# Which queue issues the stores of paired middle tiles: SyncE's or ScalarE's

## The chip, the core and the metric

One core of a Trainium2 chip runs the whole kernel. The metric is the device time of one execution in microseconds, the median of several runs. The engines are TensorE (PE in the rows, with PEld for its weight loads), VectorE (DVE), ScalarE (ACT), GpSimd (POOL) and SyncE (SP). "SPq" and "ACTq" are the rows in which SyncE's and ScalarE's sequencers issue DMAs.

## The reference

One step of a small decoder trunk with two layers, in float32, for 1024 prompt tokens and 8 sample tokens that share the weights (1032 columns in all). Layer 0 mixes the tokens with a convolution module, layer 1 with sliding-window attention; each is followed by a gated feed-forward part with a causal convolution over three tokens:

```
gu = h @ w_in
g, u = gu[..., :D_FF], gu[..., D_FF:]
gc = causal_dwconv(full, w_dw, b_dw)     # full: history rows, then g
x = x + (silu(gc) * u) @ w_down
```

D_MODEL is 1024 and D_FF is 2816. The change lies in this feed-forward part. Its product silu(gc) * u is called the middle here; it has 22 tiles of 128 rows by 1032 columns.

## The kernel before

Every float32 product is made of three matmul passes over a high part and a low part of weights and operands. So each weight quarter (128 x 512) and each operand is "split": ScalarE copies it into the high part, and VectorE or GpSimd subtracts that from the value to get the low part.

**Middle stage.** Of the 22 middle tiles of a layer the first two are made by plain matmuls. The other 20 (`f` from 2 to 21, or `e = f - 2` from 0 to 19) are made by a fast block scheme: the columns fall into two halves of 516, the weights into four quarters, and seven products (units 0 to 6) stand for eight. One tile takes seven times 24 matmuls, some 20 us. TensorE runs them in `products`; for each, it waits for the unit's split weights (`s_ul`), and for some of them for VectorE or ScalarE to have taken an earlier product out of PSUM. The third (`run(2)`) waits for `s_p1`: ScalarE's copy of the tile's first product.

ScalarE's order for a tile (in `ffn`, written out by hand): `unit_hi(f, 3)`, `copied(f, 0)` (L2106, the copy of the first product), `unit_hi(f, 4)`, `copied(f, 1)`, `unit_hi(f, 5)`, `copied(f, 2)`, `unit_hi(f, 6)`, `unit_hi(f + 1, 0)` (L2088 all of these copies), `gate_half` (L2095) and `silu_half` (L2101) of the first half, `unit_hi(f + 1, 1)` and `(f + 1, 2)`, then gate and silu of the second half. VectorE makes the gate's taps (L1527, L1529) between L2095 and L2101, and GpSimd makes the low part of each unit (L853) after ScalarE's copy.

**The pairs.** Each even tile and the odd one after it form a pair (10 per layer, `NPAIR`). The even tile lies in `EVEN` (X's tile 6, whose own content is kept in DRAM meanwhile), the odd one in `MM` (a tile of WK). VectorE's `pair_sums` (L1616 to L1620) makes differences of their halves in `T13` (X's tile 7), `T2M` (WK) and `EVEN`, and signals `s_tt` with the last one, L1620. For tiles `f - 1` with `f` even this runs early in tile `f`; for the last pair of a layer it runs in the first set of the down-projection, after that set's eighth product.

**The stores.** `store_pair` waits for `s_tt` and issues four DMAs to `mid_spill` in DRAM: `EVEN` and `T13` (from X, L575), `MM` (from WK, L575), 516 KB each, and `T2M` (from WK, 258 KB, L577). Their landing signals `s_pe`, `s_pts` and `s_ps`. VectorE waits for `s_pe` and `s_pts` in the even tile's second half, and for `s_ps` in the odd tile after, before it writes those buffers again.

SyncE runs them in its own list of loads: in each even step `e` it waits for weight sums and units, begins three weight quarters of the next tile (L543), then `store_pair`, then waits for the last unit of the tile (`s_ul`) and begins a further weight quarter of the tile after next (two DMAs, L543 or L557).

**The down-projection.** The stored pairs are loaded again as operands (`load_operands`, L588) in the layout of a second block scheme: ten sets of 14 block products (L2611), which VectorE adds into X (L1700). In the first set ScalarE splits operands (L2131) and weights (L2125), some of them for the second set. SyncE, in step `e = FA` (20), stores the last pair, waits until all `EVEN` and `T13` stores have landed (L645 is part of this step), and reloads X's tiles 6 and 7 (L646), for which VectorE waits before it adds the first product of the second set.

Of the kernel before, what the change touches and what calls it, by code (L numbers as in the profile page):

```python
# [18 lines left out]
T = SEQ + NS  # L19
# [20 lines left out]
ND = 2  # L40
NU = 7
FA = FT - ND
UA = NU * FA
NPAIR = FA // 2
# [101 lines left out]
def build(nc, a):  # L146
    ctx = ExitStack()
    with ctx:
# [14 lines left out]
        MD = nc.dram_tensor("mid_spill", (NPAIR, 7, P, HT), F32, kind="Internal").ap()  # L163
# [27 lines left out]
        WK = sb("WK", [P, 9, WKP])  # L191
# [119 lines left out]
        EVEN, T13, T2M = X[:, 6, 0:T], X[:, 7, 0:T], WK[:, 3, BANK:BANK + HT]  # L311
# [92 lines left out]
        s_tt = sem("pair_sums_ready")  # L404
# [114 lines left out]
        def _(sp):  # L519
            ready = Count()  # L520
            n = [0]
# [46 lines left out]
                sp.wait_ge(s_m, l * FT + f + 1)  # L568
                sp.dma_start(MDF[f], MM).then_inc(s_md, 16)

            def store_pair(l, j):

                sp.wait_ge(s_tt, l * NPAIR + j + 1)
                for at, src, signal in ((4, EVEN, s_pe), (2, T13, s_pts), (0, MM, s_ps)):
                    sp.dma_start(MD[j, at:at + 2].rearrange("o p n -> p o n"),  # L575
                                 src.rearrange("p (o n) -> p o n", o=2)).then_inc(signal, 16)
                sp.dma_start(MD[j, 6], T2M).then_inc(s_ps, 16)  # L577

            def load_operands(l, g, which):

                for i in which:
# [21 lines left out]
            def ffn(l):  # L603
                for f in range(ND):
                    load(halves(w_in[l], f * P), 0)
                    load(halves(w_in[l], f * P + F), 1)
                sp.wait_ge(s_w, ready.at(1))
                set_quarter(l, 0, 0)
                set_quarter(l, 0, 1)
                store_mid(l, 0)  # L610
                sp.wait_ge(s_w, ready.at())
                set_quarter(l, 0, 2)
                set_quarter(l, 0, 3)
                sp.wait_ge(s_sum, 2 if l == 0 else 4)
                set_quarter(l, 1, 3)
                sp.dma_start(XD[:, 6:8, :], X[:, 6:8, :]).then_inc(s_xst, 16)
                store_mid(l, 1)
                for e in range(LSETS):
                    sums, units, blocks = 4 * (l * LSETS + e), l * UL + NU * e, 14 * (l * NSET + e - FA)
                    if e < FA:  # L620
                        sp.wait_ge(s_us, sums + 3)
                        sp.wait_ge(s_ul, units + 1)
                        set_quarter(l, e + 1, 0)
                        set_quarter(l, e + 1, 2)
                        sp.wait_ge(s_us, sums + 4)
                        sp.wait_ge(s_ul, units + 4)
                        set_quarter(l, e + 1, 1)
                    else:
                        sp.wait_ge(s_us, sums + 3)
                        sp.wait_ge(s_ul, units + 2)  # L630
                        set_quarter(l, e + 1, 0)
                        set_quarter(l, e + 1, 2)
                        sp.wait_ge(s_us, sums + 4)
                        sp.wait_ge(s_ul, units + 1)
                        set_quarter(l, e + 1, 1)
                    if e == FA - 1:
                        sp.wait_ge(s_ud, (l + 1) * UA - 4)
                        load_operands(l, 0, range(4))
                    if e == FA:
                        load_operands(l, 1, range(4))  # L640
                    if 0 < e <= FA and e % 2 == 0:
                        store_pair(l, e // 2 - 1)
                    if e == FA:
                        sp.wait_ge(s_pe, 16 * NPAIR * (l + 1))
                        sp.wait_ge(s_pts, 16 * NPAIR * (l + 1))  # L645
                        sp.dma_start(X[:, 6:8, :], XD[:, 6:8, :]).then_inc(s_xld, 16)  # L646
                    elif e > FA:
                        g, h = (e - FA) // 2, (e - FA) % 2
                        if e == LSETS - 2:
                            load_first_mids(l)  # L650
                        elif h == 0:
                            load_operands(l, g + 1, range(4, 7))
                        elif e == FA + 1:
                            load_operands(l, 1, range(4, 7))
                        if h == 1 and g + 2 < NG:
                            for i in range(4):
                                sp.wait_ge(s_bd, blocks + max(PLACE[i, 0], PLACE[i, 1]) + 1)
                                load_operands(l, g + 2, (i,))
                    if e + 2 <= LSETS:
                        sp.wait_ge(s_ul, units + NU)  # L660
                        set_quarter(l, e + 2, 3)
                    if e == FA - 1:
                        sp.wait_ge(s_ud, (l + 1) * UA - 2)
                        load_operands(l, 0, range(4, 6))
                        sp.wait_ge(s_ud, (l + 1) * UA)
                        load_operands(l, 0, range(6, 7))
                for v in range(4, KT):
                    sp.wait_ge(s_ul, l * UL + UA + UB + v - 3)
                    down_quarter(l, v)
                if l == 0:  # L670
                    sp.wait_ge(s_bd, 14 * NSET)
                    sp.dma_start(WK[:, 7:9, 0:T], a["const_rope"].rearrange("p (a n) -> p a n", a=2)).then_inc(s_tab, 16)
                sp.wait_ge(s_ul, (l + 1) * UL)
# [1167 lines left out]
        def _(act):  # L1841
# [198 lines left out]
            def ffn(l):  # L2040
# [9 lines left out]
                def operand_sums(j):  # L2050
# [8 lines left out]
                    act.wait_ge(s_ts, ts.next())  # L2059
                    F_(T2H[:, j, :], T2F[:, j, :], ACT.Copy).then_inc(s_th, 1)  # L2060

                def last_operand_hi(j):

                    act.wait_ge(s_ts, ts.next())
                    F_(H[:, 0, 2 * j, HT:T], HF[:, 1, 2 * j, HT:T], ACT.Copy).then_inc(s_th, 1)
# [61 lines left out]
                def operand_hi(g, i):  # L2127

                    act.wait_ge(s_ml[i], 32 * (l * NG + g + 1))
                    for j in range(2):  # L2130
                        F_(operand(g, i, j, 0), operand(g, i, j, 1, True), ACT.Copy).then_inc(s_mh, mh.up())  # L2131
# [6 lines left out]
                def block_set(s):  # L2138

                    g, h = s // 2, s % 2  # L2140
                    if s == 0:
                        operand_hi(0, 3)
                        block_hi(0, 2)
                    block_hi(s, 3)
                    if s == 0:
                        operand_hi(0, 4)
                    elif s == 1:
                        operand_hi(1, 2)
                        operand_hi(1, 3)
                    elif h == 0 and g + 1 < NG:  # L2150
                        operand_hi(g + 1, 1)
                        operand_hi(g + 1, 2)
                    elif h == 1 and g + 1 < NG:
                        operand_hi(g + 1, 6)
                    block_hi(s, 4)
                    block_hi(s, 5)
                    if s == 0:
                        operand_hi(0, 5)
                    elif s == 1:
                        operand_hi(1, 4)  # L2160
                    elif h == 0 and g + 1 < NG:
                        operand_hi(g + 1, 3)
                    elif s + 1 == NSET:
                        first_mid_hi(0)
                        first_mid_hi(1)
                    block_hi(s, 6)
                    if s == 0:
                        operand_hi(0, 6)
                    if s + 1 < NSET:
                        block_hi(s + 1, 0)  # L2170
                        if s == 0:
                            operand_hi(1, 0)
                        block_hi(s + 1, 1)
                        if s == 0:
                            operand_hi(1, 1)
                        elif s == 1:
                            operand_hi(1, 5)
                            operand_hi(1, 6)
                        elif h == 0 and g + 1 < NG:
                            operand_hi(g + 1, 4)  # L2180
                        block_hi(s + 1, 2)
                        if h == 0 and 0 < g < NG - 1:
                            operand_hi(g + 1, 5)
                        elif h == 1 and g + 2 < NG:
                            operand_hi(g + 2, 0)
# [14 lines left out]
                for f in range(ND, FT):  # L2200
# [11 lines left out]
                    if f == ND:  # L2212
                        last_operand_hi(3)
                    unit_hi(f, 6)
                    if f + 1 < FT:
                        unit_hi(f + 1, 0)
                    else:
                        block_hi(0, 0)
# [752 lines left out]
```

## Time and profile before

| | us |
|---|---|
| median of 3 runs | 2330.38 |
| lowest, highest | 2329.63, 2334.66 |
| the profiled execution | 2333.13 |
| its span, first to last instruction | 2331.3 |

The profile shows one execution. Its page gives busy time per engine; other views of the same trace give the engines' busy time in chosen stretches, every instruction in order of time with the idle time before it and what ended that, and the waits grouped by who waited for whom. Times in such rows are microseconds from the span's start. The view of stages (rows 2) lists PE, PEld, DVE, ACT and POOL in that order, each with its count of instructions. A row of several like instructions in a sequence gives the first start, the time up to the last end, and their number.

### The profile page before, as it was taken

What the parts mean: (1) busy time and instruction counts of PE and PEld (TensorE: products, weight loads), DVE (VectorE), ACT (ScalarE), POOL (GpSimd) and SP (SyncE); (2) the same over time, 40 slices, a digit from 0 to 9 for tenths busy, and PEclk for the clock granted to TensorE, in tenths of its full rate; (3) what the DMA queues carried; (4) which work ended last, traced back from release to release, by engine and by line L of the source; (5) the groups of instructions that cost most, each with busy time, mean ns of one, the idle gap of its engine ahead of it and who ended that gap; (6) DMA issues with size and microseconds to landing.
All of it is one profiled execution on the core that took longest, in us unless ns stands there. A gap on an engine that the chain in (4) does not pass through costs nothing. (4 is left out here: it accounts for less than half of the span.)

```text
span 2331.3 us, 41546 instructions
## 1 busy us (share of the span) xinstructions
PE 2211.9 (95%) x16514; PEld 2152.6 (92%) x16514; DVE 1624.0 (70%) x2089; ACT 876.9 (38%) x1542; POOL 967.8 (42%) x639
## 2 busy tenths in 40 slices
PE   6999988999999999899999989899899999989997
PEld 6999987998999999899989967799899999989997
DVE  4755655378767677888664598737876776778875
ACT  5211115144444444443230078503444444443424
POOL 2235330324444444565434234333344444456551
PEclk9999996999999999999999989999999999999998
DMA  7323322212323223654322120011223232355422
GB/s 222 73 57 80 75 71 76 55 39 76 119 87 116 90 87 109 213 159 139 113 72 57 33 66 1 19 46 37 87 91 107 81 115 87 119 187 182 146 60 84
DMA packets 234416, 217.58 MB, mean 93 GB/s; under 512 B 19121, under 2 KB 192961, under 8 KB 233375
## 3 DMA queue, kind: packets, MB, share of 16 engines
q1 hardware_dynamic: 227051, 205.67, 29.4%
q10 hardware_dynamic: 7176, 9.27, 1.5%
q8 instruction: 132, 2.16, 0.4%
q14 instruction: 57, 0.47, 0.1%
HBM read 150.64 MB, written 53.54 MB: 88 GB/s over the span
## 5 line engine op out<-in xcount | busy, mean ns | idle before, releaser
L2507 PE MATMUL PS<-H,W 128*128 128x344 f32 x3312 | 536.6, 323 | 8.4 <-DVE H L1153 3.5
L2507 PEld LDWEIGHTS PS<-H,W 128*128 128x128 f32 x3312 | 528.7, 190 | 11.6 <-issue 6.2
L2551 PE MATMUL PS<-H,W 128*128 128x258 f32 x3840 | 477.0, 283 | 7.8 <-POOL W L853 4.5
L2551 PEld LDWEIGHTS PS<-H,W 128*128 128x128 f32 x3840 | 468.4, 189 | 8.9 <-DVE WK L1485 5.1
L853 POOL TENSOR_TENSOR W<-WF,W 128x512 fp32r<-128x512 f32 x180 | 256.2, 1433 | 410.1 <-DVE WK L1640 153.6
L2611 PE MATMUL PS<-OP,W 128*128 128x258 f32 x2784 | 343.0, 285 | 23.9 <-DVE X L1700 13.2
L2611 PEld LDWEIGHTS PS<-OP,W 128*128 128x128 f32 x2784 | 339.6, 191 | 26.3 <-issue 22.5
L853 POOL TENSOR_TENSOR W<-RAW,W 128x512 fp32r<-128x512 f32 x150 | 209.9, 1404 | 211.0 <-ACT W L2088 193.6
L822 POOL CAST W<-RAW 128x1024 fp32r<-128x1024 f32 x52 | 76.6, 1472 | 523.1 <-issue 236.8
L1700 DVE TENSOR_TENSOR X<-PS,X 128x516 f32<-128x516 f32 x280 | 191.9, 690 | 71.8 <-PE PS L2611 58.9
L2551 PE MATMUL PS<-TS,W 128*128 128x258 f32 x1920 | 237.3, 283 | 0.0
L2551 PEld LDWEIGHTS PS<-TS,W 128*128 128x128 f32 x1920 | 233.8, 189 | 0.0
L824 POOL TENSOR_TENSOR W<-RAW,W 128x1024 fp32r<-128x1024 f32 x52 | 143.8, 2766 | 4.2
L853 POOL TENSOR_TENSOR W<-WK,W 128x512 fp32r<-128x512 f32 x90 | 122.0, 1355 | 26.2 <-ACT W L2088 13.9
L2088 ACT ACTIVATE W<-WF 128x512 fp32r<-128x512 f32 x120 | 75.7, 631 | 126.1 <-DVE WF L1647 85.7
L2793 PE MATMUL PS<-PB,EB 128*128 128x256 f32 x864 | 110.5, 291 | 11.0 <-issue 7.8
L2793 PEld LDWEIGHTS PS<-PB,EB 128*128 128x128 f32 x864 | 109.4, 199 | 11.7 <-issue 8.3
L1527 DVE SCALAR_TENSOR_TENSOR WK<-WK,FPAR 128x516 f32<-128x516 f32 x80 | 61.8, 773 | 79.8 <-ACT WK L2095 79.8
L2551 PE MATMUL PS<-T3H,W 128*128 128x258 f32 x640 | 110.0, 284 | 3.4 <-ACT WK L2106 3.4
L2101 ACT ACTIVATE WK<-WK 128x516 f32<-128x516 f32 x80 | 50.9, 636 | 159.4 <-DVE WK L1476 93.4
L1551 DVE TENSOR_TENSOR PS<-PS,WK 128x516 f32<-128x516 f32 x40 | 28.1, 702 | 115.0 <-PE PS L2551 115.0
L965 POOL TENSOR_TENSOR PX<-PX,SMALL 128x1024 f32<-128x1024 f32 x32 | 60.6, 1894 | 103.2 <-DVE SMALL L1029 103.2
(292 smaller groups left out, 3360.1 us busy)
## 6 DMA issues: line engine op xcount, KB each, us to landing
RAW<-in_ffn_w_in SPq DMA_DIRECT2D x280, 128.0 KB, 2.9
OPF<-mid_spill SPq DMA_DIRECT2D x116, 258.0 KB, 4.3
mid_spill<-X SPq DMA_DIRECT2D x40, 516.0 KB, 3.9
RAW<-in_ffn_w_down SPq DMA_DIRECT2D x140, 128.0 KB, 2.9
RAW<-in_conv_w_pw SPq DMA_DIRECT2D x48, 256.0 KB, 4.2
mid_spill<-WK SPq DMA_DIRECT2D x20, 516.0 KB, 5.6
PB<-GS SPq DMA_DIRECT2D x128, 64.0 KB, 2.0
RAW<-in_attn_w_qkv SPq DMA_DIRECT2D x24, 256.0 KB, 3.9
```

Of the source, the lines that this page charges most:

```text
L822: nc.gpsimd.tensor_copy(W[:, slot, 0, :], RAW[:, slot, :]).then_inc(s_hi, hi.up())
L824: nc.gpsimd.tensor_tensor(W[:, slot, 1, :], RAW[:, slot, :], W[:, slot, 0, :].bitcast(F32), ALU.subtract).then_inc(s_w, ready.up())
L853: nc.gpsimd.tensor_tensor(unit(1, n), src, unit(0, n).bitcast(F32), ALU.subtract).then_inc(s_ul, 1)
L965: nc.gpsimd.tensor_tensor(PX[:, b], PX[:, b], SMALL[:, b, 6, :].unsqueeze(2).broadcast_to((P, GROUP, 2 * P)), ALU.mult).then_inc(s_pn, 1)
L1527: v.scalar_tensor_tensor(t, GB[:, 1 + lo:1 + hi], fpar(f, base + FR_W + 1), t, ALU.mult, ALU.add).then_inc(s_v, own.up())
L1700: v.tensor_tensor(xs, product(slot), xs, ALU.add).then_inc(s_br, 1)
L2088: F_(unit(0, n), src, ACT.Copy).then_inc(s_uh, 1)
L2101: F_(TT[:, lo:hi], TT[:, lo:hi], ACT.Silu).then_inc(s_silu, silu.up())
L2507: last = matmul(PS[:, 3 * side + c, 0:CH], W[:, slot, wp, k * P:(k + 1) * P], H[:, hp, k, c * CH:(c + 1) * CH], start=(k == 0 and q == 0), ...
L2551: last = matmul(PS[:, 2 * slot + c, 0:QC], unit(wp, w0)[:, j * P:(j + 1) * P], operand(hp, j)[:, c * QC:(c + 1) * QC], start=(opened and j ...
L2611: last = matmul(PS[:, 2 * slot + c, 0:QC], unit(wp, n)[:, (2 * j + x) * P:(2 * j + x + 1) * P], operand(g, i, j, hp)[:, c * QC:(c + 1) * Q ...
L2793: last = matmul(PS[:, 6 + g % 2, (g // 2) * SPP:(g // 2 + 1) * SPP], EB[:, g % 2, wp, NPH * (NLAG - 1 - j):NPH * (NLAG - j), :].rearrange( ...
```

## The change

`store_pair` is taken from SyncE's list and put, with the same wait and the same four DMAs, into ScalarE's. For pairs 0 to 8 of a layer it stands after `unit_hi(f, 6)` of each even tile `f` from 4 to 20; for the last pair, after the split of the seventh operand (`operand_hi(0, 6)`) in the first set of the down-projection. SyncE keeps its waits for the landing.

```
@@ SyncE @@
-            def store_pair(l, j):
-
-                sp.wait_ge(s_tt, l * NPAIR + j + 1)
-                for at, src, signal in ((4, EVEN, s_pe), (2, T13, s_pts), (0, MM, s_ps)):
-                    sp.dma_start(MD[j, at:at + 2].rearrange("o p n -> p o n"),
-                                 src.rearrange("p (o n) -> p o n", o=2)).then_inc(signal, 16)
-                sp.dma_start(MD[j, 6], T2M).then_inc(s_ps, 16)
-
...
                     if e == FA:
                         load_operands(l, 1, range(4))
-                    if 0 < e <= FA and e % 2 == 0:
-                        store_pair(l, e // 2 - 1)
                     if e == FA:
                         sp.wait_ge(s_pe, 16 * NPAIR * (l + 1))
@@ ScalarE @@
+                def store_pair(j):
+
+                    act.wait_ge(s_tt, l * NPAIR + j + 1)
+                    for at, src, signal in ((4, EVEN, s_pe), (2, T13, s_pts), (0, WK[:, 6, 0:T], s_ps)):
+                        act.dma_start(MD[j, at:at + 2].rearrange("o p n -> p o n"),
+                                      src.rearrange("p (o n) -> p o n", o=2)).then_inc(signal, 16)
+                    act.dma_start(MD[j, 6], T2M).then_inc(s_ps, 16)
+
...
                     block_hi(s, 6)
                     if s == 0:
                         operand_hi(0, 6)
+                        store_pair(NPAIR - 1)
                     if s + 1 < NSET:
                         block_hi(s + 1, 0)
...
                     unit_hi(f, 6)
+                    if f > ND and f % 2 == 0:
+                        store_pair((f - ND) // 2 - 1)
                     if f + 1 < FT:
                         unit_hi(f + 1, 0)
```

## Rows read from the trace of the kernel before

**Rows 1.** The page, part 1: busy time, share of the span, instructions of each engine.

```profile
PE 2211.9 (95%) x16514; PEld 2152.6 (92%) x16514; DVE 1624.0 (70%) x2089; ACT 876.9 (38%) x1542; POOL 967.8 (42%) x639
```

**Rows 2.** Stretch: length, busy time by engine, clock, DMA share, GB/s; middle, down-projection.

```profile
590.11:934.20 344.09, 344.09 (x2859) 344.09 (x2858) 242.48 (x356) 150.61 (x255) 158.95 (x120) 1.00 0.33 102
967.00:993.30 26.30, 20.89 (x168) 20.35 (x168) 21.26 (x30) 8.62 (x17) 13.33 (x9) 1.00 0.69 224
```

**Rows 3.** Order of time (start, length, instruction, idle before): VectorE, GpSimd, TensorE, first pair.

```profile
587.62 1.66 DVE L1620 TENSOR_TENSOR X<-WK 128x516 f32<-128x516 f32 x1
...
588.69 1.74 POOL L853 TENSOR_TENSOR W<-RAW,W 128x512 fp32r<-128x512 f32 x1
...
592.77 0.76 DVE L1527 SCALAR_TENSOR_TENSOR WK<-WK,FPAR 128x516 f32<-128x516 f32 x1 [0.96 <-ACT WK L2095]
...
601.68 5.93 PE L2551 MATMUL PS<-TS,W 128*128 128x258 f32 x48
```

**Rows 4.** Order of time, SyncE's queue, the first pair's stores and the loads after.

```profile
589.31 0.90 SPq L575 DMA_DIRECT2D mid_spill<-X  x2
590.25 0.88 SPq L575 DMA_DIRECT2D mid_spill<-WK  x1
591.17 1.24 SPq L577 DMA_DIRECT2D mid_spill<-WK  x1
592.45 2.58 SPq L543 DMA_DIRECT2D RAW<-in_ffn_w_in  x2
```

**Rows 5.** Order of time, ScalarE, the same stretch.

```profile
590.37 0.63 ACT L2088 ACTIVATE W<-RAW 128x512 fp32r<-128x512 f32 x1 [1.83 <-PE PS L2551]
591.85 0.82 ACT L2095 ACTIVATE WK<-WK,FPAR 128x516 f32<-128x516 f32 x1 [0.85 <-DVE WK L1554]
...
601.88 0.60 ACT L2106 ACTIVATE WK<-PS 128x516 f32<-128x516 f32 x1
```

**Rows 6.** Order of time, GpSimd and VectorE, where L853 and L1527 met.

```profile
1916.81 1.29 POOL L853 TENSOR_TENSOR W<-WK,W 128x512 fp32r<-128x512 f32 x1
1917.59 1.07 DVE L1527 SCALAR_TENSOR_TENSOR WK<-WK,FPAR 128x508 f32<-128x508 f32 x1 [1.06 <-ACT WK L2095]
```

**Rows 7.** Order of time, VectorE and ScalarE, one of the three other pairs.

```profile
1826.60 1.77 DVE L1620 TENSOR_TENSOR X<-WK 128x516 f32<-128x516 f32 x1
...
1829.82 0.82 ACT L2095 ACTIVATE WK<-WK,FPAR 128x516 f32<-128x516 f32 x1 [0.90 <-DVE WK L1554]
```

**Rows 8.** Order of time, convolution stage: DMA issues of ScalarE, then of SyncE.

```profile
171.54 2.44 ACTq L1982 DMA_DIRECT2D CONV<-CP  x4
...
177.52 2.64 ACTq L1982 DMA_DIRECT2D CONV<-CP  x4
...
177.27 11.23 SPq L684 DMA_DIRECT2D PB<-GS  x16
```

**Rows 9.** Order of time around layer 0's last pair: ScalarE, VectorE, GpSimd, TensorE.

```profile
960.97 0.63 ACT L2125 ACTIVATE W<-RAW 128x512 fp32r<-128x512 f32 x1 [1.17 <-DMA RAW<-in_ffn_w_down]
...
963.55 1.67 DVE L1620 TENSOR_TENSOR X<-WK 128x516 f32<-128x516 f32 x1
...
977.00 0.70 DVE L1700 TENSOR_TENSOR X<-PS,X 128x516 f32<-128x516 f32 x1 [3.65 <-DMA X<-x_spill]
...
967.57 3.52 POOL L853 TENSOR_TENSOR W<-RAW,W 128x512 fp32r<-128x512 f32 x2
...
967.13 8.90 PE L2611 MATMUL PS<-OP,W 128*128 128x258 f32 x72 [1.36 <-DVE X L1700]
977.85 1.67 PE L2611 MATMUL PS<-OP,W 128*128 128x258 f32 x12 [1.81 <-DVE X L1700]
981.47 4.54 PE L2611 MATMUL PS<-OP,W 128*128 128x258 f32 x36 [1.95 <-DVE X L1700]
```

**Rows 10.** Waits of SyncE's queue: us in total, times, longest us.

```profile
SPq L645 <- DMA mid_spill<-X: 4.1, 2, 2.8
```

**Rows 11.** Order of time, TensorE, the second set in layer 1.

```profile
2096.31 1.69 PE L2611 MATMUL PS<-OP,W 128*128 128x258 f32 x12 [1.98 <-DVE X L1700]
```

## The prediction

> **What bounds it.** I read the busy shares first, then one row per stage, then, for one middle tile, each engine's order of time. TensorE is busy 95% of the span and ScalarE 38% [rows 1], so the question is only where TensorE waits and what comes last there. The stretches with the stores show two cases [rows 2]. In the stage that makes the middle tiles TensorE's busy time equals the stretch, 344.09 of 344.09 us in layer 0, the clock granted in full: nothing can be gained there, only lost. Where the down-projection begins, TensorE is busy 20.89 of 26.30 us: what is stored, loaded back or split late there moves the end.
>
> Who issues the stores, and when? After the pair's last sum on VectorE (ends 589.28) [rows 3] SyncE issues four stores from 589.31 to 592.41, 3.10 us in all, and only then the next two weight loads [rows 4]. Two issues of the same size take 0.90 us, the third alone 0.88 and the half-sized fourth 1.24: they are held back by something that fills. ScalarE meanwhile is idle from 588.54, and its next copy (L2088) could not start before 590.37 in any case, since TensorE released it then [rows 5]. The stores' start is thus free for ScalarE; their length is not.
>
> **Middle stage, 18 pairs.** (Twenty pairs are stored; the last of each layer falls into the next part.) Nothing is added to the DMA traffic: 80 issues leave SyncE's queue and join ScalarE's. SyncE gains 3.1 us per pair and its two loads go out some 2 us sooner, but TensorE has no wait there to give back: worth nothing. VectorE waits for the stores' landing only when it next writes these buffers, in the second half of the tile or in the next tile, after more than the 3.1 us by which anything could shift: nothing either. No work for POOL's queue is added.
>
> The cost is what queues behind the stores on ScalarE. With an issue time S = 3.10 us ScalarE is free at 592.41 instead of idling until 590.37. Then come the copy (0.63) and the gate half (L2095), which starts near 593.04 rather than 591.85: 1.19 late, and VectorE's tap (L1527) with it, from 592.77 to 593.96. But POOL takes the copied weights up at once, near 593.1, and the two engines exclude each other: where the same tap met the same POOL operation, POOL ran 1916.81 to 1918.10 and the tap took 1.07 us instead of 0.76, ending 0.56 after POOL [rows 6]. So here POOL ends near 594.4, the tap near 595.0 instead of 593.53: some 1.5 us late.
>
> From there to the copy of the next tile's first product (L2106), ScalarE and VectorE release one another in turn without slack, so L2106 ends at 602.48 + 1.5 = 604.0 [rows 5]. TensorE needs it halfway through the 48 matmuls that begin at 601.68, at 604.6 [rows 3]. All of the delay is covered, 0.6 us remain, and a stall begins at S = 3.7 us. If that cover is gone, each further microsecond costs as much per pair. The delay doesn't carry over: TensorE is the one who releases ScalarE's copies in the tile after.
>
> Three of the 18 pairs are worse off. There VectorE's last sum ends at 1828.37 and the gate half starts 1.45 us later, not 2.57 later as in the others [rows 7]; that is 1.12 less room, so they stall from S = 2.6.
>
> What is S on ScalarE? The trace has no such store on it. Below: four issues at the pace of the first two, 1.8 us, which gains nothing. Above: the 3.10 of SyncE plus the whole 2.58 of the two loads that SyncE will now issue at the same time, 5.68 us [rows 4], which costs 15 x 2.0 + 3 x 3.1 = 39 us. The nearest row is the convolution stage, where both queues issue at once: ScalarE's four issues take 2.64 us beside SyncE's and 2.44 alone, while SyncE's sixteen take 11.23 [rows 8]. They cost one another 0.2 us. I take S = 3.3: 15 pairs stall by nothing, three by 0.7, **+2.1 us**.
>
> A page speaks against this. The Trainium skill (Perfetto Trace Analysis, "DMA Instruction — HWDGE (DVE, Sync)") says that the sequencers share one descriptor generator, locked for one at a time, and that the profiled time of an issue includes the wait for the lock. By that both loads could stand between ScalarE's stores, as in the first rival; the convolution rows bear it out only in small part, for sixteen issues beside eight cost 0.2 us per four.
>
> **The last pair of each layer.** Its sums end at 965.22, in the first set of the down-projection, and ScalarE, free from 959.80, will stand before that wait; behind it queue the weight copies and operand copies of set 1 [rows 9]. Now the copy for the first product of set 1 is done at 961.60, but POOL, busy elsewhere, takes it up at 967.57 and finishes two in 3.52 us. After: ScalarE free near 968.4, copy to 969.0, POOL done with the first near 970.8 and, behind two operand copies, with the second near 972.5, instead of 971.1. TensorE's row of 72 matmuls is two products of set 0 and four of set 1, 1.46 us each; the second of those four starts at 972.5 rather than 971.5, and the four end near 976.9 rather than 976.0. The next product waited until 977.85 anyway, for VectorE's add at 977.00, which waited 3.65 us for the reload of X's last tiles [rows 9]. The delay is covered, with 0.95 to spare.
>
> That reload is begun by SyncE once the X stores have landed. SyncE is no earlier for being rid of them: it issues them as soon as the sums are done, and so will ScalarE. It waited 4.1 us for their landing in both layers together, 2.8 in layer 0 [rows 10], so 1.3 in layer 1. The 1.5 between them I put down to operand loads still ahead in the same queue in layer 0; on a queue of their own the stores may land up to that much sooner. I take 1.2 us of it in layer 0 and none in layer 1: **-1.2 us**. Bounds: +1 if the copies are later still, and in the other direction the second rival.
>
> **Sum.** The profiled execution took 2333.13 us (span 2331.3, the rest around it): + 2.1 - 1.2 = 2334.0. It lies 2.75 above the median of the three runs, 2330.38, so the forecast for the median is 2331.3.
>
> **Rivals.** *Slower: the issue on ScalarE is longer than the cover.* Its place is the wait of TensorE for L2106 in the next tile; it decides from S = 3.7 us. SyncE's two loads become due when POOL ends the tile's last weight, at 590.43 [rows 3], about a microsecond into the stores; if each of the two stands before one of ScalarE's, at 11.23/16 = 0.70 each [rows 8], S = 4.5, the stall is 15 x 0.8 + 3 x 1.9 = 17.7 us, and the time 2330.4 + 17.7 - 1.2 = 2346.9. For it: the third and fourth store are already held back. Against: the 0.2 us of rows 8. From S = 3.8 on, the result is slower by over 0.2%.
>
> *Faster: the reload comes so early that TensorE's two waits of 1.81 and 1.95 us behind it go* (the first is 1.98 in layer 1) [rows 9, 11]. Since set 1's first products now end 0.9 later, at most 2.9 us per layer are left: 2330.4 - 5.8 = 2324.6. It needs landings over 2 us earlier in both layers, and rows 10 have only 1.3 to give in layer 1; the rest would have to come from the reload passing the two last stores, which now stand ahead of it in one queue. The Trainium skill (DMA: Bandwidth & Descriptors, "Queues, rings and completion order") says that each DMA engine takes turns between queues, which would let it; no row here shows a reload beside stores of another queue.
>
> **Numbers.** Within 0.2% (4.7 us; about what a measurement of this kernel can tell from no change): 0.66, the forecast, its own range 2326 to 2335. Slower: 0.27, since the room of 0.4 us above my S is less than my ignorance of it. Faster: 0.07. The range for 8 in 10 is 2326 to 2344: the upper end stands for S = 4.3 (15 x 0.6 + 3 x 1.7 = 14 us); beyond it and below 2326 I leave about one in ten each.
>
> **What would show it.** Right: four ScalarE-queue issues per pair summing to 3.1 to 3.6 us, right behind VectorE's last sum; the first gate half after them 1.2 to 1.7 us later against that sum than now; TensorE still busy through the whole middle stage but for three pairs; the reload within 1.5 us of its present place after the last sum. Wrong: a wait of TensorE for L2106 in every pair (S was over 3.7), a wait of TensorE for the split of set 1's first weights that lasts beyond the wait for the reload, or a wait of VectorE for the stores' landing in the middle stage.

## The result and the profile after

The changed kernel is slower: 2364.72 us median against 2332.52 for the kernel before (the three executions above and a fourth, 2336.18), ratio 1.0145, 95% interval 1.012 to 1.0171. The forecast was 2331.3, in a range that ended at 2344. The profiled execution took 2369.39 us, its span 2367.5, that is 36.2 more than the span before.

Part 1 of the page (busy time, share, instructions) answers to [rows 1]: the same instructions, TensorE a point lower.

```profile
PE 2229.3 (94%) x16514; PEld 2164.4 (91%) x16514; DVE 1633.2 (69%) x2089; ACT 874.4 (37%) x1542; POOL 968.4 (41%) x639
```

The stretches of the two middle stages, layer 0 and layer 1, and two short ones inside layer 0 (columns as in [rows 2]: length, busy time of PE, PEld, DVE, ACT, POOL, granted clock, DMA share, GB/s):

```profile
587.66:930.00 342.34, 331.38 (x2711) 329.72 (x2710) 237.62 (x338) 141.10 (x240) 152.85 (x113) 0.99 0.30 95
763.40:766.80 3.40, 3.40 (x17) 3.40 (x18) 2.38 (x4) 2.18 (x4) 2.22 (x2) 0.51 0.02 5
893.10:896.50 3.40, 3.40 (x18) 3.40 (x18) 2.31 (x4) 1.75 (x4) 2.52 (x2) 0.50 0.02 5
1724.90:2066.00 341.10, 330.87 (x2707) 329.20 (x2706) 236.06 (x338) 140.81 (x240) 151.92 (x113) 0.99 0.30 95
```

Where [rows 2] had TensorE busy in the whole stretch, 11.0 us are missing in layer 0 and 10.2 in layer 1 (each stretch ends ahead of its layer's last middle pair). There are also times at half clock (1.2 GHz), which the middle stage did not have before. TensorE's waits name the cause (us in total, times, longest), first in the kernel before, then in the changed one:

```profile
PE PS L2551 <- DVE PS L1563: 3.2, 2, 1.6
PE PS L2552 <- DVE PS L1553: 26.3, 21, 2.5
```

Of these 21, 18 (22.3 us) lie in the middle pairs, one in each pair; there the kernel before has none. L1553 is `upper_half` (L1563 before), a sum on VectorE that signals s_c22; run(6), the matmuls of a tile's last product, waits for it. In the kernel before it stood like this (order of time: start, length, instruction):

```profile
593.56 0.76 DVE L1529 SCALAR_TENSOR_TENSOR WK<-WK,FPAR 128x516 f32<-128x516 f32 x1
594.24 0.70 DVE L1563 TENSOR_TENSOR PS<-PS,WK 128x516 f32<-128x516 f32 x1
...
593.01 8.84 PE L2551 MATMUL PS<-H,W 128*128 128x258 f32 x72
```

The PE row is three products of 24 matmuls. A product takes 2.90 us (24 matmuls begin at 587.21, the next row at 590.11), so run(6) is due at 595.9. `upper_half` ends at 594.94, behind both taps: 1.0 us to spare, and no wait to be seen. Now the first pair of the changed kernel, ScalarE, VectorE and TensorE:

```profile
587.69 0.94 ACTq L2056 DMA_DIRECT2D mid_spill<-X  x2
588.66 0.90 ACTq L2056 DMA_DIRECT2D mid_spill<-WK  x1
589.58 1.35 ACTq L2058 DMA_DIRECT2D mid_spill<-WK  x1
591.03 0.63 ACT L2086 ACTIVATE W<-RAW 128x512 fp32r<-128x512 f32 x1 [4.12 <-issue]
591.57 0.81 ACT L2093 ACTIVATE WK<-WK,FPAR 128x516 f32<-128x516 f32 x1
...
592.48 1.11 DVE L1517 SCALAR_TENSOR_TENSOR WK<-WK,FPAR 128x516 f32<-128x516 f32 x1 [2.29 <-ACT WK L2093]
593.63 0.76 DVE L1519 SCALAR_TENSOR_TENSOR WK<-WK,FPAR 128x516 f32<-128x516 f32 x1
594.30 0.70 DVE L1553 TENSOR_TENSOR PS<-PS,WK 128x516 f32<-128x516 f32 x1
...
591.39 3.06 PE L2552 MATMUL PS<-H,W 128*128 128x258 f32 x24
595.05 6.04 PE L2552 MATMUL PS<-H,W 128*128 128x258 f32 x48 [0.61 <-DVE PS L1553]
```

Read it from the top (issuing does not count as busy, so the next row of ScalarE shows it as idle time): issues of 3.24 us, the weight copy (L2086) behind them, the gate half (L2093), the tap stretched to 1.11 as forecast, the second tap, `upper_half`, and only then run(6), 0.61 late. Against [rows 4, 5], the whole is what the prediction described; only the one who waits at its end is another.

The second pair is worse (VectorE, GpSimd, ScalarE, TensorE):

```profile
624.88 1.79 DVE L1607 TENSOR_TENSOR X<-WK,X 128x516 f32<-128x516 f32 x1
626.59 1.78 DVE L1608 TENSOR_TENSOR WK<-WK,X 128x516 f32<-128x516 f32 x1
628.40 1.78 DVE L1610 TENSOR_TENSOR X<-WK 128x516 f32<-128x516 f32 x1
...
624.27 3.55 POOL L843 TENSOR_TENSOR W<-WF,W 128x512 fp32r<-128x512 f32 x2 [1.46 <-ACT W L2086]
...
633.80 0.63 ACT L2086 ACTIVATE W<-RAW 128x512 fp32r<-128x512 f32 x1 [5.54 <-PE PS L2552]
...
637.81 6.04 PE L2552 MATMUL PS<-H,W 128*128 128x258 f32 x48 [2.01 <-DVE PS L1553]
```

Here each of VectorE's three sums met an operation of GpSimd (the two shown, and a third from 628.34) and took some 1.78 us; in the other pairs only the third does, with 1.68, and the first two take 0.68 each. Such pairs are called "slow sums" below. The sums, and so the stores, end 1.16 us later against TensorE: stall 2.01.

Over the 18 middle pairs one rule, read off from them, fits all stalls within 0.03 us: with d the time from the end of the last sum to the start of the weight copy behind the stores, **stall = d - 2.78 us, or d - 1.62 with slow sums**. The first pair: the sum ends at 587.66, d = 3.37, rule 0.59; the second: 630.18, d = 3.62, rule 2.00. Seven of 18 pairs have slow sums. The 18 stalls add up to 22.3 us. In four places, right behind stalls of 2 us, the granted clock is at half for 3.4 us, two of which are shown above. There a matmul begins every 0.21 us instead of every 0.12, which costs some 1.5 us each time, 5.9 in all. When the start of every matmul is compared with that of the same matmul in the trace of before, the middle stages lost 33.1 of the 36.2 us and the two boundaries between middle stage and down-projection 3.5 (there the clock stood at half for 20.5 us instead of 10.2; why was not tried); the rest is 0.4 sooner. Each stall costs a little more than its gap: a product's row reads 3.06 us long, but the next may begin 2.90 after it began, so the gap of 0.61 was a loss of 0.76 (591.39 + 2.90 = 594.29, begun 595.05). The second matmul behind it begins 0.22 us after the first, not 0.12, and loses another 0.10. For 18 stalls these two come to 4.8 us; 22.3 + 5.9 + 4.8 = 33.0 of the 33.1.

### The profile page after: what moved, and what is told of

Read it like the earlier page. It is cut to its first block and busy times, and to the rows that moved or that the text cites. A ratio compares the mean times of both kernels' runs of the same rounds, so it can differ in the third digit from the quotient of the medians.

```text
span 2367.5 us, 41546 instructions
## 1 busy us (share of the span) xinstructions
PE 2229.3 (94%) x16514; PEld 2164.4 (91%) x16514; DVE 1633.2 (69%) x2089; ACT 874.4 (37%) x1542; POOL 968.4 (41%) x639
## 5 line engine op out<-in xcount | busy, mean ns | idle before, releaser
L2552 PE MATMUL PS<-H,W 128*128 128x258 f32 x3840 | 488.9, 286 | 30.8 <-DVE PS L1553 26.3
L2612 PE MATMUL PS<-OP,W 128*128 128x258 f32 x2784 | 348.3, 287 | 21.2 <-DVE X L1690 9.3
L1517 DVE SCALAR_TENSOR_TENSOR WK<-WK,FPAR 128x516 f32<-128x516 f32 x80 | 68.0, 850 | 116.1 <-ACT WK L2093 116.1
L2086 ACT ACTIVATE W<-WF 128x512 fp32r<-128x512 f32 x120 | 75.7, 631 | 119.6 <-DVE WF L1637 83.0
L2086 ACT ACTIVATE W<-RAW 128x512 fp32r<-128x512 f32 x100 | 62.1, 623 | 118.7 <-PE PS L2552 71.0
```

Source lines behind the costliest of these rows:

```text
L1517: v.scalar_tensor_tensor(t, GB[:, 1 + lo:1 + hi], fpar(f, base + FR_W + 1), t, ALU.mult, ALU.add).then_inc(s_v, own.up())
L2086: F_(unit(0, n), src, ACT.Copy).then_inc(s_uh, 1)
L2552: last = matmul(PS[:, 2 * slot + c, 0:QC], unit(wp, w0)[:, j * P:(j + 1) * P], operand(hp, j)[:, c * QC:(c + 1) * QC], start=(opened and j ...
L2612: last = matmul(PS[:, 2 * slot + c, 0:QC], unit(wp, n)[:, (2 * j + x) * P:(2 * j + x + 1) * P], operand(g, i, j, hp)[:, c * QC:(c + 1) * Q ...
```

## Experiments

**Theory A**: the delay of ScalarE's gate half reaches TensorE through `upper_half`, and long stalls cost clock besides. **B**: the queue, its issues or the transfers cost it, wherever they stand. **C**: the predicted chain (L2106, copied(0)) limits. **D**: the last pair is to blame.

**1. `upper_half` ahead of the taps** (VectorE only; the stores stay as changed).

```
                     dve.wait_ge(s_gf, 2 * n + 1)
+                    upper_half(f)
                     taps(f, 0, HT).then_inc(s_gc, gc.up())
...
                     first_half(f)
-                    upper_half(f)
```

> The changed kernel with one order changed on VectorE: upper_half (the sum that signals s_c22, for which the matmuls of product 6 wait) stands ahead of the two taps of the first half and no longer behind them; the stores stay on ScalarE's queue, all four at the place of the change. Theory A (ScalarE's first gate half comes about 1.5 us later, the taps with it, upper_half behind the taps, and TensorE stalls on it, 0.6 to 2.5 us a pair): the 18 stalls of run(6) on upper_half are gone, as it can then run while VectorE waits for the gate half; what is left is what the prediction forecast for later consumers, about 0.9 us in those pairs whose sums are late (3 to 9 of 18). Time: +0 to +9 us against the kernel before (the changed kernel: +32), no fall of the granted clock inside the middle stages. Rival B (stores on ScalarE's queue cost what they cost by the queue itself or by contention of the transfers): the time stays within 5 us of the changed kernel. Rival C (the wait for copied(0) limits, the step of the prediction): stalls of about the same sum stay and are put down to s_p1, ACT's copies.

Measured: 2331.99 us against 2329.65, ratio 1.0031 (1.0011 to 1.0051). In the middle stages no wait on `upper_half` is left. The last of the three rows (the first two are VectorE's) shows what is:

```profile
620.91 0.70 DVE L1554 TENSOR_TENSOR PS<-PS,WK 128x516 f32<-128x516 f32 x1 [1.40 <-PE PS L2552]
622.96 1.18 DVE L1517 SCALAR_TENSOR_TENSOR WK<-WK,FPAR 128x516 f32<-128x516 f32 x1 [1.34 <-ACT WK L2093]
...
755.31 1.95 PE L2552 MATMUL PS<-TS,W 128*128 128x258 f32 x14 [0.23 <-ACT WK L2104]
```

`upper_half` (L1554 here) now runs 2 us ahead of the tap. TensorE's waits are put down to L2104, the copied(0) of the prediction (L2106 before): 0.07 to 0.6 us in 17 of the 18 pairs, 4.2 in all, with the clock at full in the middle stages. Matmul by matmul these lost 9.0 us: the 4.2 and, as above, some 0.26 behind each of the 17 gaps (4.5) make 8.7 of them. The profiled execution is still 4 us shorter than that of before, since the stages ahead of the middle one had 37.5 us at half clock and not 68.3. Here all 18 pairs had slow sums (I had expected 3 to 9), with issues of 2.8 to 3.9 us. The prediction had such pairs stall from 2.6; since the chain behind the taps no longer holds `upper_half` (0.6 us) that is 3.2, which fits most of the stalls to 0.1 us (issue 3.52: 0.25; the worst fit, 3.43, has 0.46). So A holds, and C is real but looser: it limits once the first wait is gone.

**2. The stores taken apart**: EVEN and T13 at the place of the change, MM and T2M behind the gate half (`store_front` begins the first two, `store_rest` the others).

```
                     if f > ND and f % 2 == 0:
-                        store_pair((f - ND) // 2 - 1)
+                        store_front((f - ND) // 2 - 1)
...
                     gate_half(f, 0, HT)
+                    if f > ND and f % 2 == 0:
+                        store_rest((f - ND) // 2 - 1)
```

> The changed kernel with the stores of a middle pair taken apart on ScalarE: EVEN and T13 at the place of the change (0.9 us of issue, into an idle time of 1.8 us), MM and T2M behind the first gate half (2.3 us, into an idle time of 1.7 us ahead of the first silu half). The last pair stays as changed. The same issues on the same queue and the same bytes. Theory A (the delay of the gate half is the cost): the gate half is no longer late, so the stalls on upper_half are gone: -1 to +5 us against the kernel before, where the first silu half comes up to 0.6 us later and has cover. Rival B (the queue, its issue time or contention of the transfers is the cost): within 5 us of the changed kernel, +27 to +37.

Measured: 2330.22, ratio 1.0012 (0.9996 to 1.0028). ScalarE's order of time:

```profile
625.76 0.89 ACTq L2056 DMA_DIRECT2D mid_spill<-X  x2
626.81 0.63 ACT L2097 ACTIVATE W<-RAW 128x512 fp32r<-128x512 f32 x1 [1.83 <-PE PS L2565]
628.29 0.82 ACT L2104 ACTIVATE WK<-WK,FPAR 128x516 f32<-128x516 f32 x1 [0.85 <-DVE WK L1544]
628.29 0.37 ACTq L2062 DMA_DIRECT2D mid_spill<-WK  x1
628.70 0.52 ACTq L2064 DMA_DIRECT2D mid_spill<-WK  x1
```

The stretch (columns as above):

```profile
586.40:918.00 331.60, 331.60 (x2755) 331.60 (x2754) 238.79 (x346) 145.29 (x247) 153.53 (x115) 1.00 0.32 103
```

The copy waits for TensorE again (1.83, as in [rows 5]), the gate half starts on time, TensorE is busy throughout. Same queue, same issues, same bytes, no loss: B falls. And MM's and T2M's issues, 1.6 us after the first two, take 0.37 and 0.52 us instead of 0.90 and 1.35. (In the six pairs with slow sums only some 0.5 us lie between, and they take about 0.6 and 1.4.)

**3. The stores one step later**, between the weight copy and the gate half.

```
                     unit_hi(f, 6)
-                    if f > ND and f % 2 == 0:
-                        store_pair((f - ND) // 2 - 1)
                     if f + 1 < FT:
                         unit_hi(f + 1, 0)
                     else:
                         block_hi(0, 0)
+                    if f > ND and f % 2 == 0:
+                        store_pair((f - ND) // 2 - 1)
                     gate_half(f, 0, HT)
```

> The changed kernel with the stores of a middle pair one step later on ScalarE: behind the weight unit of the next row (unit_hi(f+1,0)), directly ahead of the first gate half, and no longer ahead of that unit. Theory A: the weight unit is in time, but the gate half now begins at the unit's end plus the whole issue time (3.2 to 3.5 us), some 1.6 us later than in the changed kernel, so each of the 18 stalls on upper_half grows by 1.2 to 1.6 us: 22 to 29 us more than the changed kernel, and more falls of the granted clock (up to another 20 us). Rival B (a cost of the queue): no difference from the changed kernel over 5 us.

Measured: 2350.18 in one run, +20.5, where the changed kernel has +32. A miss in size and in sign against the changed kernel. ScalarE and TensorE:

```profile
626.52 0.63 ACT L2086 ACTIVATE W<-RAW 128x512 fp32r<-128x512 f32 x1 [1.83 <-PE PS L2552]
626.55 0.89 ACTq L2056 DMA_DIRECT2D mid_spill<-X  x2
627.47 0.91 ACTq L2056 DMA_DIRECT2D mid_spill<-WK  x1
628.40 1.52 ACTq L2058 DMA_DIRECT2D mid_spill<-WK  x1
629.96 0.82 ACT L2093 ACTIVATE WK<-WK,FPAR 128x516 f32<-128x516 f32 x1 [2.81 <-issue]
...
633.10 3.16 PE L2552 MATMUL PS<-H,W 128*128 128x258 f32 x24 [0.88 <-DVE PS L1553]
```

The stores begin when TensorE releases the copy, 1.1 us after the sums, but the copy no longer follows them. The gate half starts 4.5 us after the sums rather than 3.9, and the stall is 0.88 instead of 0.6; I had expected it to grow by 1.2 to 1.6. With slow sums the copy is out before the sums end, so these stall by only 1.1. They were 3 of 18 here. The stalls come to 17.4 us, none over 1.4, with no half clock in the middle; matmul by matmul the middle stages lost 22.1 us (the gaps and 18 x 0.26), against 33.1 in the changed kernel. A holds as to the place; my number for it was wrong, and "later" was not "worse", for what the place does to the slow sums and the clock I had left out.

**4. Only the last pair of each layer on ScalarE's queue**, at the place of the change, the middle pairs on SyncE's.

```
-                    if 0 < e <= FA and e % 2 == 0:
+                    if 0 < e < FA and e % 2 == 0:
                         store_pair(l, e // 2 - 1)
...
                         operand_hi(0, 6)
+                        store_pair(NPAIR - 1)
```

> The kernel before with only the last pair of each layer stored from ScalarE's queue, at the place of the change; the 18 middle pairs stay on SyncE's queue. Theory A: the middle stages are as before (TensorE 100% busy, no stall), and the boundaries of both layers lose some of the wait for the reload of the residual (in the changed kernel the gaps there were 5.3 and 4.6 us where they were 6.7 and 6.5): -1 to -4 us against the kernel before. Rival D (the last pair, in front of the block of units on ScalarE, is where the change lost): slower than before by over 5 us.

Measured: 2330.04, ratio 1.0007 (0.9992 to 1.0021). D falls; the gain is not there either. Matmul by matmul against the trace of before, the boundary of layer 0 is 0.4 us later and that of layer 1 is 0.6 earlier. The reload on SyncE's queue in the kernel before, then here, and the add that waits for it here:

```profile
971.21 0.33 SPq L646 DMA_DIRECT2D X<-x_spill  x1
...
970.93 0.32 SPq L646 DMA_DIRECT2D X<-x_spill  x1
...
976.83 0.70 DVE L1700 TENSOR_TENSOR X<-PS,X 128x516 f32<-128x516 f32 x1 [4.25 <-DMA X<-x_spill]
```

The sums ended at 965.01, so the reload goes out 5.92 us behind them; before, it was 5.99 (sums at 965.22). Here a queue of their own brought the stores home no sooner. In layer 0 of the other kernels with the last pair on ScalarE's queue it is 5.0 to 6.3, and the add comes 11.2 to 11.9 us behind the sums, where the three with it on SyncE's queue have 11.3 to 11.8: a reload begun sooner brought the add no sooner.

**5. Half the dose**: of each middle pair EVEN and T13 on ScalarE, the rest on SyncE (its part of the edit is not shown).

```
                     unit_hi(f, 6)
+                    if f > ND and f % 2 == 0:
+                        store_front((f - ND) // 2 - 1)
```

> Half the dose: EVEN and T13 of each middle pair on ScalarE's queue at the place of the change (0.9 us of issue), MM and T2M, and the whole last pair, on SyncE's queue as before. Theory A, with the rule read from the changed kernel (stall of run(6) = ScalarE's issue time less 2.65 us, or less 1.48 us where the three sums took 1.8 us each): 0.9 us is under both, so no stall in the middle stages, -1 to +3 us against the kernel before. A cost that goes by issues on ScalarE's queue, whatever the place, would show half the loss of the changed kernel, +14 to +18.

Measured: 2333.37 against 2330.91, ratio 1.0013 (0.9998 to 1.0029); no stall in the middle stages. Layer 0's (columns as above):

```profile
585.20:917.00 331.80, 331.80 (x2757) 331.80 (x2756) 235.49 (x345) 145.26 (x245) 152.99 (x115) 1.00 0.33 103
```

The cost has a threshold and does not go by issues. Two pairs, the 15th and the 18th of the twenty, come close to it: there T13's issue took over 2 us, d is 2.73 and 2.68 against the rule's 2.78, and `upper_half` ends 0.05 and 0.06 us before run(6) is due. In the others the two issues of either queue run beside one another and all four are done in 0.98 us, where one queue took 3.1.

**6. The delay without an issue**: the kernel before, with one wait on ScalarE.

```
                     unit_hi(f, 6)
+                    if f > ND and f % 2 == 0:
+                        act.wait_ge(s_pts, 16 * (l * NPAIR + (f - ND) // 2))
```

> A delay without issues: the kernel before, all stores on SyncE's queue, but ScalarE, at the place where the change begins the stores, waits until the store of T13 of this pair has landed (4.3 to 4.9 us after the sums, by the landings of the kernel before, where the issues of the changed kernel hold it 3.3 us). Theory A: the same stalls of run(6) on upper_half, larger by the longer delay: 1.7 to 2.3 us in a pair with quick sums, 2.9 to 3.4 with slow ones, 18 of them: 31 to 50 us, and falls of the granted clock on top, +35 to +70 us against the kernel before, with no DMA issue on ScalarE at all. A cost of the queue or of DMA issue on ScalarE: no loss, within 5 us of the kernel before.

Measured: 2395.48, ratio 1.0264 (1.0227 to 1.0301), +65, with every store on SyncE's queue. Third pair, ScalarE and TensorE:

```profile
680.85 0.63 ACT L2088 ACTIVATE W<-RAW 128x512 fp32r<-128x512 f32 x1 [5.91 <-DMA mid_spill<-X]
681.39 0.81 ACT L2095 ACTIVATE WK<-WK,FPAR 128x516 f32<-128x516 f32 x1
...
684.86 1.99 PE L2553 MATMUL PS<-H,W 128*128 128x258 f32 x12 [2.38 <-DVE PS L1563]
```

A short stretch behind the fourth pair's stall (columns as above):

```profile
730.40:733.80 3.40, 3.40 (x18) 3.40 (x18) 2.27 (x5) 1.55 (x3) 2.53 (x2) 0.51 0.00 0
```

TensorE's waits:

```profile
PE PS L2553 <- DVE PS L1563: 43.2, 20, 3.8
```

The rule from the changed kernel gives these stalls too: d = 4.63 with quick sums 1.85 (measured 1.84), d = 5.16 2.38 (2.38), d = 4.60 with slow sums 2.98 (2.97). The 18 add up to 40.0 us; d was 4.3 to 6.6 us, in six pairs above the 4.9 that I had expected. The clock is at half in 11 places, 40.9 us, which costs 16.4 (part of it passes in the stalls themselves), and the starts behind the gaps lose 5.4. Together that is the 61.8 us that the middle stages lost. Delay alone makes the loss, and the clock follows the stalls, not the queue of the stores.

**7. The pair sums ahead of the last weight sums** on VectorE, stores as changed.

```
-                    last_weight_sums(f)
                     if f % 2 == 0 and f > ND:
                         pair_sums(f - 1)
+                    last_weight_sums(f)
```

> The changed kernel with one order changed on VectorE: in the rows that follow a finished pair the three pair sums stand ahead of the two last weight sums and no longer behind them. They no longer meet GpSimd's instructions there, so all take about 0.7 us in every pair, and are done 2 to 4 us sooner; the stores then begin when ScalarE has done the weight unit ahead of them, 0.8 us sooner in a pair with quick sums and 1.9 us in one with slow sums. Theory A: no more of the 1.9 to 2.5 us stalls, 0 to 0.1 us left of the others: 0 to +5 us against the kernel before. If the weight sums, 2.1 us later, limit instead, stalls of products 4 or 5 on GpSimd's L843 appear: up to +20. Rival B: no difference from the changed kernel.

Measured: 2331.26, ratio 0.9997 (0.9986 to 1.0009): the loss is gone whole. VectorE's order of time:

```profile
619.37 0.70 DVE L1607 TENSOR_TENSOR X<-WK,X 128x516 f32<-128x516 f32 x1
619.98 0.69 DVE L1608 TENSOR_TENSOR WK<-WK,X 128x516 f32<-128x516 f32 x1
620.70 0.70 DVE L1610 TENSOR_TENSOR X<-WK 128x516 f32<-128x516 f32 x1
```

Layer 0's middle stage (columns as above):

```profile
580.90:912.00 331.10, 331.10 (x2750) 331.10 (x2750) 217.29 (x341) 141.98 (x247) 147.42 (x116) 1.00 0.32 101
```

In all 18 pairs the sums take 0.7 us each and no stall is left; the later weight sums limit nothing. The stores go out sooner against TensorE by 1.8 us (quick sums) and 3.0 (slow ones), more than the 0.8 and 1.9 expected, but take 3.4 to 4.0 us to issue; `upper_half` keeps 0.3 to 1.0 us to spare. The profiled execution is the longest of the ten (2340.24 us); what it has above the trace of before lies outside the middle stages.

**8. The changed kernel again.**

> The changed kernel once more, beside the runs of this call. Theory A: each of the 18 middle pairs stalls run(6) by the issue time less 2.65 us where the three sums were quick, less 1.48 us where they took 1.8 us each, within 0.1 us; the count of slow sums, 7 of 18 in the first trace, may differ by some, and the granted clock falls to half only behind stalls of about 2 us: 17 to 30 us of stalls, +24 to +40 us in all against the kernel before.

Measured: 2361.29, ratio 1.0133 (1.0103 to 1.0163). Two of 18 pairs had slow sums in this profile, stalls came to 16.4 us by the same rule (17 to 30 were expected), and the clock was at half once in the middle stages, behind a stall of 1.95 us:

```profile
1850.60:1854.00 3.40, 3.40 (x17) 3.40 (x17) 2.34 (x4) 2.19 (x4) 2.25 (x2) 0.51 0.00 0
```

With 4.8 behind the gaps and 1.5 for the clock that is 22.7 us, and matmul by matmul the middle stages lost 22.6. How often GpSimd gets in front of VectorE differs by execution; the 0.6 us of the pairs with neither slow sums nor a long issue does not.

## Why the prediction was wrong

- **Issue time on ScalarE**: taken 3.3, measured 3.2 to 3.5 in 15 of the 18 middle pairs, 3.7 to 4.1 in three. Right: with SyncE's two loads issued beside them they take 0.1 to 0.4 us more than on SyncE's queue. The three long ones hold one long issue of T13 or MM. SyncE's queue has such pairs too: in experiment 4 (3.1, and 3.2 to 3.5 in four pairs), and in the trace that the prediction read, where the 7th and the 12th of the twenty took 4.1 and 4.0 us, above its own threshold of 3.7; it took the first pair's 3.10 for all. By the page of the Trainium skill that the prediction weighed (Perfetto Trace Analysis, "DMA Instruction — HWDGE (DVE, Sync)"), read as it read it, whole loads could have stood between the stores; the traces agree with that only by the 0.1 to 0.4 us.
- **Delay of the gate half and the tap**: taken 1.5 us at an issue time of 3.10, GpSimd's collision included. Right: in the first pair (3.24) the gate half starts 1.34 us later behind the sums than before, the tap took 1.11 us and ends 1.68 later.
- **Who is late next**: "All of the delay is covered, 0.6 us remain, and a stall begins at S = 3.7 us." This step failed. From the tap on I followed the chain of ScalarE and VectorE to the next tile's first copy, and left out what stands on VectorE directly behind the two taps: `upper_half`, with TensorE waiting for it 1.0 us later. By the rule the stall begins at an issue time of 2.65 us (d is 0.13 longer), and of 1.48 with slow sums, where I had 3.7 and 2.6. Experiment 1 takes that one link out, and the predicted chain appears behind it, looser than predicted: 4.2 us of gaps, where the prediction's 2.6 would have given some 15 for 18 slow pairs with these issue times. None of the three signs of being wrong that the prediction listed came; the wait was one it had not looked for.
- **Slow sums**: taken as fixed, three pairs as in the trace of before. They were 7 and 2 in two profiles of the changed kernel, and 3, 6 and 18 in experiments 3, 2 and 1, whose VectorE and GpSimd work is the same or nearly so; what decides the number was not tried.
- **The clock**: not in the sum. Behind a stall of about 2 us it can cost 1.5 us more.
- **Boundary**: taken -1.2 us; measured by itself, +0.4 and -0.6 us, and +0.0007 of the time with an interval over zero. What failed is the step from a queue of their own to an earlier add: in experiment 4 the reload began no sooner, and where it did begin sooner the add did not follow. Whether operand loads ahead in the queue held the stores stays open.
- **The slower rival**, at 0.27, had the right sign and a time of 2346.9, through the wrong place: it needed S = 4.5 and TensorE waiting for copied(0). TensorE's waits in the middle pairs of the changed kernel are all on `upper_half`. One of its sums is off: at S = 3.8 the prediction's own terms give 15 x 0.1 + 3 x 1.2 - 1.2 = 3.9 us, not yet 0.2%; nothing hangs on it.

## What to carry to other kernels

Issuing DMAs is work in the order of the engine that issues them: before moving issues to an idle engine, find its next instruction with a consumer and follow *every* instruction queued behind that consumer, not only the longest chain; slack that shows as no wait can be 1 us. A share of 38% busy says nothing about it; the idle time at that place does (1.8 us for 3.3 us of issue), and the same four issues in two gaps showed no loss. If the order must stay, moving up what releases the issues (experiment 7) does as well. No version here beats the kernel before: its middle stage already keeps TensorE busy throughout.

## What was not expected of the hardware

The granted clock fell to half, mostly for 3.4 us, at or right behind stalls of 1.7 to 3.8 us: 11 times in experiment 6, 4 times in the changed kernel (behind four of its five stalls of 2.0), once in experiment 8, and never in a middle stage whose stalls stayed under 1.4 us (experiments 1 to 5 and 7). Not every longer stall brought it (one of 2.54 in the changed kernel did not), and what decides that is open. The time of an issue depends on what was issued just before on the same queue: the two last stores take 2.25 us right behind the first two and 0.89 us when 1.6 us lie between, and in experiment 5 all four, two on either queue, are issued in 0.98 us. One issue of T13, MM or T2M is long (1.2 to 2.6 us) in a few pairs of most kernels, above all the 7th, 12th, 15th and 18th of the twenty, whichever queue begins it; why was not tried.
